# A PEER expert stage taken tile by tile, with gathers of both tables interleaved and the second table in blocks of 8 tokens x 16 rows

### What does this kernel compute?

```python
def peer_ffn(h, w_q, sub_keys, u, v):            # h: 512 x 1024, K = 16, nk = 128
    q = (h @ w_q).reshape(b, t_len, H, 2, PEER_D_QUERY // 2)
    s = jnp.einsum('bthcd,hckd->bthck', q, sub_keys)
    s_top, i_top = lax.top_k(s, K)
    cand = (s_top[..., 0, :, None] + s_top[..., 1, None, :]).reshape(b, t_len, H, K * K)
    best, j = lax.top_k(cand, K)
    i1 = jnp.take_along_axis(i_top[..., 0, :], j // K, axis=-1)
    i2 = jnp.take_along_axis(i_top[..., 1, :], j % K, axis=-1)
    experts = (i1 * nk + i2).reshape(-1, H * K)
    gates = jax.nn.softmax(best, axis=-1).reshape(-1, H * K)
    ...
        act = jax.nn.gelu(jnp.einsum('cd,ckd->ck', xc, u[ec]))
        return jnp.einsum('ck,ckd->cd', (act * gc), v[ec])

x = x + y @ w_out
x = x + peer_ffn(rms_norm(x, norm_ffn_g), peer_w_q, peer_sub_keys, peer_u, peer_v)
out = rms_norm(x, norm_final_g)
```

### What was edited?

Steps are ordered tile by tile, all 8 heads of a tile before the next tile, and the loops are unrolled. The query weights and keys are loaded in every step. Gathers of the two tables alternate on GpSimd, the second table 20 places behind the first; each table has a ring of 8 buffers in place of 16. The row numbers are transposed (by VectorE and a small matmul), so that one gather of the second table takes 16 rows for each of 8 tokens. ScalarE then builds 16 blocks of 128x32 a step, and TensorE multiplies four gathered buffers in four groups of 32 columns (still 32 matmuls a step, each with 128x32 weights); the sums of all 8 heads stay in PSUM, so that they are added to the stream once a tile.

```diff
+RING = 8
+LAG = 20
...
-    u = high.take(16, D)
...
+    v_ring = high.take(RING, D)
+    u_ring = high.take(RING, D)
...
+    GROUP = [4 * (m % 4) + m // 4 for m in range(16)]
...
-            def load(h):
-                for s in range(2):
-                    if not isinstance(h, int):
-                        sp.wait_ge(s_out, 2 * h + s + 1)
-                    sp.dma_start(ring[:, s, :, :].rearrange("p c n -> p (c n)"),
-                                 K.wq_sk[2 * h + s]).then_inc(wq_in[s], 16)
-
             sp.dma_start(K.x1.rearrange("p t d -> p (t d)"), K.x.rearrange("p t d -> p (t d)")).then_inc(x_in, 16)
...
-            load(0)
-            sp.dma_start(g_row, K.g_fin.to_broadcast([P, D])).then_inc(g_in, 16)
-            sp.wait_ge(s_out, NT)
-            with sp.Fori(0, NH - 1) as h:
-                load(h + 1)
...
-            with pool.Fori(0, N // 2) as i:
-                for par in range(2):
-                    n = 2 * i + par
-                    pool.wait_ge(idx_set, n + 1)
-                    for k in range(16):
-                        pool.wait_ge(u_used, n * 16 + k + 1)
-                        pool.sem_inc(waited, 1)
-                        pool.indirect_dma_start(
-                            u[:, k, :], None, K.peer_u,
-                            bass.IndirectOffsetOnAxis(ap=idx[:, par, k:k + 1], axis=0)).then_inc(u_in[k], 16)
+            def get_u(p):
+                n, k, s = p // 16, p % 16, p % RING
+                if k == 0:
+                    R.await_(pool, "idx", n)
+                if p >= RING:
+                    pool.wait_ge(u_used, p - RING + 1)
+                pool.indirect_dma_start(
+                    u_ring[:, s, :], None, K.peer_u,
+                    bass.IndirectOffsetOnAxis(ap=idx[:, n % 4, k:k + 1], axis=0)).then_inc(u_in[s], 16)
+
+            def get_v(p):
+                n, m, s = p // 16, p % 16, p % RING
+                if p == 0:
                     pool.wait_ge(y_out, 2 * NT)
-                    for k in range(16):
-                        if k == 15:
-                            pool.wait_ge(h_kept, NT)
-                        pool.wait_ge(v_used, n * 16 + k + 1)
-                        pool.sem_inc(waited, 1)
-                        pool.indirect_dma_start(
-                            w[k], None, K.peer_v,
-                            bass.IndirectOffsetOnAxis(ap=idx[:, par, k:k + 1], axis=0)).then_inc(v_in[k], 16)
-
-        @block.tensor
+                if m == 0:
+                    pool.wait_ge(idxT_kept, n + 1)
+                if p >= RING:
+                    pool.wait_ge(v_used, p - RING + 1)
+                g = GROUP[m]
+                pool.indirect_dma_start(
+                    v_ring[:, s, :], None, K.peer_v,
+                    bass.IndirectOffsetOnAxis(ap=idxT[:, n % 4, g:g + 1], axis=0)).then_inc(v_in[s], 16)
+
+            for p in range(16 * N + LAG):
+                if p < 16 * N:
+                    get_u(p)
+                if p >= LAG:
+                    get_v(p - LAG)
...
+            def queries(n):
+                t = n // NH
                 pe.wait_ge(hT_kept, 2 * t + 2)
-                if t:
-                    pe.wait_ge(q_kept, t)
+                if n:
+                    pe.wait_ge(s_kept, n)
                 for s in range(2):
-                    pe.wait_ge(wq_in[s], 16)
+                    pe.wait_ge(wq_in[s], 16 * n + 16)
                     for c in range(DC):
...
-            def add_rows(n, par):
-
-                pe.wait_ge(y_kept, n + 1)
-                for k in range(16):
-                    pe.wait_ge(diag_set, n * 16 + k + 1)
-                    pe.wait_ge(v_in[k], n * 16 + 16)
-                    for half in range(2):
-                        mm = pe.matmul(ps[:, 2 * par + half, :], diag[:, k % 4, :],
-                                       w[k][:, half * 512:(half + 1) * 512],
-                                       start=(k == 0), stop=(k == 15))
-                    mm.then_inc(v_used, 1)
...
+            def weight_rows(n):
+
+                G.await_(pe, "by_row", n)
+                pe.wait_ge(idxT_kept, min(n + 3, N))
+                pe.matmul(ps[:, 5, 16:32], flat(by_row_w), of_eight, start=True, stop=True).then_inc(wT_out, 1)
+
+            def add_rows(n, q):
+
+                t, h = n // NH, n % NH
+                if q == 0:
+                    pe.wait_ge(block_set, n + 1)
+                    if h == 0 and t:
+                        pe.wait_ge(y_kept, t)
+                for half in range(2):
+                    for j in range(4):
+                        p = 16 * n + 4 * q + j
+                        s = p % RING
+                        if half == 0:
+                            pe.wait_ge(v_in[s], 16 * (p // RING) + 16)
+                        mm = pe.matmul(ps[32 * j:32 * j + 32, half, :], block[:, n % 2, 4 * j + q, :],
+                                       v_ring[:, s, half * 512:(half + 1) * 512],
+                                       start=(h == 0 and q == 0), stop=(h == NH - 1 and q == 3))
+                        if half == 1:
+                            mm.then_inc(v_used, 1)
...
+            index_rows(0)
+            index_rows(1)
+            for n in range(N + 1):
+                if n:
+                    weight_rows(n - 1)
+                if n + 2 < N:
+                    queries(n + 2)
+                if n:
+                    add_rows(n - 1, 0)
+                if n + 2 < N:
+                    scores(n + 2)
+                if n:
+                    add_rows(n - 1, 1)
+                    add_rows(n - 1, 2)
+                if n + 2 < N:
+                    index_rows(n + 2)
+                if n:
+                    add_rows(n - 1, 3)
...
-                    G.await_(act, "wt", n)
-                    for k in range(16):
-                        act.wait_ge(v_used, n * 16 + k + 13)
-                        nc.scalar.activation(diag[:, k % 4, :], K.ident, ACT.Copy,
-                                             scale=wt[:, par, k:k + 1]).then_inc(diag_set, 1)
...
+            def keep_weights(n):
+                act.wait_ge(wT_out, n + 1)
+                if n:
+                    act.wait_ge(block_set, n)
+                nc.scalar.copy(wT, ps[:, 5, 16:32]).then_inc(wT_kept, 1)
+
+            def blocks(n):
+
+                act.wait_ge(wT_kept, n + 1)
+                if n > 1:
+                    act.wait_ge(v_used, 16 * (n - 1))
+                for g in range(16):
+                    b = nc.scalar.activation(block[:, n % 2, g, :], place[:, g % 4, :], ACT.Copy, scale=wT[:, g:g + 1])
+                b.then_inc(block_set, 1)
...
+            def keep_rows(n):
+
+                dve.wait_ge(idxT_out, n + 1)
+                if n > 3:
+                    dve.wait_ge(v_used, 16 * (n - 3))
+                v.tensor_copy(idxT[:, n % 4, :], ps[:, 5, 0:16]).then_inc(idxT_kept, 1)
+
+            def dots(n, q):
+
+                for k in range(4 * q, 4 * q + 4):
+                    p = 16 * n + k
+                    s = p % RING
+                    dve.wait_ge(u_in[s], 16 * (p // RING) + 16)
+                    v.tensor_tensor_reduce(out=u_ring[:, s, :], in0=u_ring[:, s, :], in1=K.h2[:, n // NH, :], scale=1.0,
+                                           scalar=0.0, op0=ALU.mult, op1=ALU.add,
+                                           accum_out=z[:, n % 2, k:k + 1]).then_inc(u_used, 1)
...
+            def add_up(t):
+                dve.wait_ge(v_used, 16 * NH * (t + 1))
                 x = K.x1[:, t, :]
-                v.tensor_tensor(x, flat(ps[:, 2 * par:2 * par + 2, :]), x, ALU.add).then_inc(y_kept, 1)
+                v.tensor_tensor(x, flat(ps[:, 0:2, :]), x, ALU.add).then_inc(y_kept, 1)
...
+            best_keys(1)
+            route(1)
+            keep_rows(0)
+            keep_rows(1)
             dve.wait_ge(g_in, 16)
-            head(NH - 1, last=True)
-            add_up(N - 1, NT - 1)
-            finish(NT - 1, 0)
-            finish(NT - 2, 1)
+            for n in range(N + 1):
+                if n < N:
+                    dots(n, 0)
+                if n:
+                    weigh(n - 1)
+                if n < N:
+                    dots(n, 1)
+                if n + 2 < N:
+                    best_keys(n + 2)
+                if n < N:
+                    dots(n, 2)
+                if n + 2 < N:
+                    route(n + 2)
+                if n < N:
+                    dots(n, 3)
+                if n + 2 < N:
+                    keep_rows(n + 2)
+                if n < N:
+                    gelu_arg(n)
+                if n > NH and n % NH == 1:
+                    finish(n // NH - 1, 1)
+                if n and n % NH == 0:
+                    add_up(n // NH - 1)
+                    finish(n // NH - 1, 0)
```

More of the change, by code:

```diff
@@ L1226, in experts @@
     ps, sem = K.ps, K.sem
-    low = Space(K.sb, K.LOW, K.F0)
-    w = [low.take(D) for _ in range(7)]
-    mem = Space(K.sb, low.at, K.F0)
```

(193 more changed lines are left out.)

214 lines of the change are left out of this document (64 added, 150 removed).

### What does the profiler show before the change?

How to read it: one execution, slowest core, us unless ns; L and a number is a source line. 1 busy time by engine, 2 the same in 40 slices (tenths; PEclk the granted TensorE clock), 3 DMA queues, 4 the chain that set the end, 5 groups by cost and what they waited for, 6 DMA issues and landing times.

```text
span 2250.2 us, 23952 instructions
## 1 busy us (share of the span) xinstructions
PE 1877.9 (83%) x6038; PEld 1013.4 (45%) x6038; DVE 1354.7 (60%) x3412; ACT 466.7 (21%) x1229; POOL 1101.2 (49%) x1110
## 2 busy tenths in 40 slices
PE   7997998969999998997977976977877877876776
PEld 3445545549888855443433432332333333332332
DVE  2004354466566535977677677677667677777754
ACT  1001444433233301111111111111111111111121
POOL 2000000002221107877777777777777777777772
PEclk9996566658699979998988988899898898988898
DMA  4211000010000028899999999999999999999994
GB/s 170 76 65 38 1 0 0 0 75 1 1 1 0 1 77 318 327 409 410 409 409 409 409 409 409 410 409 403 397 402 401 398 398 394 403 405 398 409 405 188
DMA packets 157609, 576.26 MB, mean 256 GB/s; under 512 B 18400, under 2 KB 18400, under 8 KB 156896
## 3 DMA queue, kind: packets, MB, share of 16 engines
q0 software_dynamic: 147456, 536.94, 60.5%
q1 hardware_dynamic: 8624, 34.63, 4.2%
q10 hardware_dynamic: 1456, 3.88, 0.5%
HBM read 571.19 MB, written 2.10 MB: 255 GB/s over the span
## 4 chain that ended last, share of the span: by engine, by line
PE 27%; DMA 24%; DVE 5%; issue 4%; POOL 3%; ACT 1%; ACTq 0%; POOLq 0%; DVEq 0%
DMA sb<-in_peer_u,sb 24%; PE ps L1395 24%; POOL sb L1313 3%; PE ps L1336 3%; DVE sb L1634 2%; ACT sb L1459 1%; PE ps L1357 0%; DVE sb L1647 0%; PE ps L1375 0%; DVE sb L1639 0%; DVE sb L1641 0%; DVE sb L1651 0%; DVE sb L1645 0%; DVE sb L1649 0%; DVE sb L1643 0%
## 5 line engine op out<-in xcount | busy, mean ns | idle before, releaser
L1395 PE MATMUL ps<-sb 128*128 128x512 f32 x2048 | 953.5, 629 | 273.2 <-ACT sb L1459 272.5
L1634 DVE CUSTOM_DVE_ANT_0 sb<-sb 128x1024 f32<-128x1024 f32 x512 | 625.0, 1225 | 330.7 <-DMA sb<-in_peer_u,sb 311.1
L1395 PEld LDWEIGHTS ps<-sb 128*128 128x128 f32 x2048 | 411.9, 203 | 810.1 <-issue 810.1
L1313 POOL DMA_INDIRECT sb<-in_peer_u,sb x512 | 500.8, 978 | 283.7 <-issue 235.4
L1322 POOL DMA_INDIRECT sb<-in_peer_v,sb x512 | 520.1, 1016 | 158.8 <-issue 141.7
L1459 ACT ACTIVATE sb<-sb 128x128 f32<-128x128 f32 x512 | 195.1, 399 | 595.1 <-PE ps L1395 578.4
L1114 PE MATMUL ps<-sb 128*128 128x128 f32 (+2 forms) x1408 | 190.3, 301 | 1.5 <-DVE sb L899 1.5
L1114 PEld LDWEIGHTS ps<-sb 128*128 128x128 f32 (+1 forms) x1408 | 185.7, 215 | 10.2 <-issue 6.5
L768 POOL TENSOR_TENSOR sb<-sb 128x512 f32<-128x512 f32 x24 | 33.4, 1422 | 308.0 <-ACT sb L998 308.0
L372 POOL COPY sb<-sb 128x256 f32 x4 | 1.9, 512 | 324.5 <-DVE sb L486 195.8
L303 PE MATMUL ps<-sb 128*128 128x512 f32 x352 | 153.0, 598 | 2.0 <-DVE sb L240 2.0
(11 more groups left out here) (248 smaller groups left out, 1685.0 us busy)
## 6 DMA issues: line engine op xcount, KB each, us to landing
sb<-in_w_ch SPq DMA_DIRECT2D x22, 512.0 KB, 3.2
sb<-in_wq_sk SPq DMA_DIRECT2D x16, 576.0 KB, 6.9
sb<-in_peer_u,sb POOLq DMA_INDIRECT x512, 19.1
sb<-in_peer_v,sb POOLq DMA_INDIRECT x512, 19.4
sb<-in_w_out SPq DMA_DIRECT2D x1, 4096.0 KB, 13.0
sb<-in_x SPq DMA_DIRECT2D x4, 512.0 KB, 5.8
sb<-sb SPq DMA_DIRECT2D x16, 128.0 KB, 2.3
sb<-in_x SPq DMA_DIRECT2D x1, 2048.0 KB, 8.0
```

The lines of the kernel that those rows point to most:

```text
L1313: pool.indirect_dma_start(u[:, k, :], None, K.peer_u, bass.IndirectOffsetOnAxis(ap=idx[:, par, k:k + 1], axis=0)).then_inc(u_in[k], 16)
L1395: mm = pe.matmul(ps[:, 2 * par + half, :], diag[:, k % 4, :], w[k][:, half * 512:(half + 1) * 512], start=(k == 0), stop=(k == 15))
L1634: v.tensor_tensor_reduce(out=u[:, k, :], in0=u[:, k, :], in1=K.h2[:, t, :], scale=1.0, scalar=0.0, op0=ALU.mult, op1=ALU.add, accum_out=z[ ...
```

### How long did it take before?

| what | before |
|---|---|
| time, median of 2 runs | 2223.18 us (2223.06 to 2223.29) |
| span of the profiled execution | 2250.2 us |
| its instructions | 23952 |
| busy: TensorE / VectorE / GpSimd / ScalarE | 83% / 60% / 49% / 21% |
| moved by DMA | 576.26 MB, mean 256 GB/s |

### Did it help?

Change in run time: +6.1%.

| what | before | after |
|---|---|---|
| time, median of 2 runs | 2223.18 us | 2367.95 us (2367.27 to 2368.63) |
| ratio, 95% interval | 1 | 1.061 (1.045 to 1.078), slower |
| span of the profiled execution | 2250.2 us | 2366.6 us |
| first gather to the end of the span | 1403.0 us | 1536.8 us |
| moved by DMA | 576.26 MB | 604.86 MB |

The change costs 145 us by the two medians (their quotient alone would be 1.065, inside the interval). From the first gather on, the two traces differ by 134 us. The 11 us between these figures can't be placed. So single executions are best compared from the first gather on.

What follows compares the result with a forecast made beforehand. The prediction took the transfers to set the pace in the expert layer. 2223 + 69 + 30 - 20 = 2302 us, with 25 us more for slowed issues, gave 2327 us, range 2280 to 2400.

Steps and rivals of the forecast that it cites:

- The transfers set the pace: Expert layer: DMA share 1.03 at 409 GB/s from 1200 to 1500 us, TensorE busy for 241 and VectorE for 210.
- 69 us for 48 more loads of 576 KB: Query weights and keys loaded in each of 32 steps, 64 loads for 16: 28.3 MB more at 409 GB/s, 69 us.
- 25 us for slowed issues: GpSimd's gather issues: five a step slowed by bursts of dot products, 45 us against the transfers' 44; 25 us taken.
- 30 us lost at the start: First gathers: a ring of 8 is full after 10 us, then waits for the first dot product, losing about 30 us.
- 20 us come back at the end: Last 25 us: with interleaved gathers TensorE's backlog is at most a ring, so about 20 us come back.
- The other side, 2215 us: Whole kernel: new loads fit where transfers idle, rings keep the queue full from the start, only the shorter tail counts: 2215 us.

Runs made afterwards that it cites:

- the small loads alone: Changed kernel, but from the second step on only the keys (64 KB) of each pair of query weights and keys loaded, not 576 KB: 2360.5 us, ratio 1.054.

### Why was the prediction right in its direction and short in its size?

The prediction was 2327 us, in a range of 2280 to 2400; the kernel took 2368, from 2223 before.

- **Main cause of the measured outcome.** GpSimd's gather issues, slowed by VectorE's long dot products, set the pace. The mean issue grew from 0.98 to 1.13 us, and with the 0.30 us after each of 32 issues that is 45.9 us of a step of 46.3, against 42.5 before. An issue that begins while a dot product runs ends 0.89 us after it, and one that begins outside takes 0.94 us; after the change 201 of 552 issues began inside one and took 1.45 us on the mean, up to 2.0. With dot products of 128 in place of 1024 columns and small query loads the issues took 0.95 us and the kernel ran at 0.996 of the time before; with the small loads alone it stood at 1.054. An added wait between dot products, and nothing else, took that kernel with small loads from 1.054 to 1.038, and the changed kernel itself from 1.061 to 1.041.
- **"The transfers set the pace."** This held for the kernel before: 24.8 MB of extra loads cost it 59 us, where its 409 GB/s gives 61. For the changed kernel the prediction had both bounds, 44 us a step for the transfers and 45 for the issues. There the issues held alone: 32.5 MB fewer gained 0.7%, less than the intervals can tell from nothing, and nothing at all in the traces from the first gather on.
- **"69 us for 48 more loads of 576 KB."** The bytes are right, and the floor of 44 us a step that they raise is real, but it lies under the 46 us of the issues. As a price of the loads the 69 us failed, as taking the bytes away did not give them back. In the sum it does no harm, because the next term was counted from that floor upward.
- **"25 us for slowed issues."** This is the term that was mis-sized. The mechanism was right: the forecast had five slowed issues a step, 45 us for the issues against 44 for the transfers. 69 + 25 = 94 us is that same step of 45 us against some 42 before (32 x 3 = 96). Measured were 46.2 us against 42.1 over 29 steps, 118 us more, or some 130 over 32. The 36 us between 130 and 94 are most of the 41 us by which the forecast was short. Issues of 1.5 us and more came out as forecast, 90 among 552 or 5.2 a step; what was left out are the milder ones, as 12 issues a step, not five, began inside a dot product and lost 0.5 us each, 6 us in all for the forecast's 5.
- **"30 us lost at the start."** Measured 31 us by the bytes of the first 100 us, and 35 by gathers issued: GpSimd waited 41 us for the first dot product with eight gathers out.
- **"20 us come back at the end."** Measured 16 us by the bytes of the last 50 us, and 20 by gathers issued.
- **The other side, 2215 us.** It needed the rings to stay full from the start and the loads to be free. The loads were nearly free, but because the issues cost more still.

Still open: what the added loads would cost beside short dot products (an estimate from their bytes is 2.2 us a step, 32 times); and 11 of the 145 us, which lie outside what the two traces compare.

### What carries over to other kernels?

A queue of gathers has two speeds, the bytes it moves and the rate at which GpSimd issues it, and here they were 3% apart (1.28 and 1.24 us a gather), so a change of VectorE's rhythm moved the bound from one to the other. Of two such bounds the longer counts, and a term for the second is counted from the first upward. Before work on VectorE is regrouped, look at what an issue costs while it runs in bursts: the row was there in the trace of before, at the start of the expert layer, where issues took 1.99 us. What counts is where in a dot product an issue begins: with dot products 0.13 us apart and the issues in step with them, an issue took 0.98 us; with 0.23 us between them and the issues out of step part of the time, 1.07. The landing time of a gather helps to tell which bound holds, among kernels with the same buffers: with rings of 8 it was 10.3 us at 402 GB/s, and 6.3 to 7.3 us when the issues held. (With 16 buffers a table it was 19 us.)

### What did the runs show of the hardware?

- The matmul with 128x32 weights is no shorter by itself (826 ns against 629, at a granted clock of 0.79 against 0.90), but four column groups overlap: where four gathered buffers are there, four such matmuls start within 0.02 us (142 times from 1200 to 2000 us). In the chain of waits of after, eight take 2.03 us, a quarter of a microsecond each, where the 128x128 ones of before start every 0.43 us:

```profile
1547.32 2.03 PE ps L1406 x8
```

- Adding up once a tile has a price of its own: VectorE waits for TensorE's last rows of the tile, twice in 800 us of after, 9.4 us each, and the steps at those places are 3 to 5 us longer than their neighbours.

```profile
DVE sb L1681 <- PE ps L1406: 18.8, 2, 9.6
```
